# Twelve load slots in the first stage, and 48 modulation tiles as rows in four column groups of TensorE

## What was changed

The ring of slots has 12 slots for the first stage's chunks and tiles, and 8 from the first MLP on. The 16 KB per partition that this takes lay unused between `wh` and `h`. TensorE takes 48 tiles, 16 each of sc1, sh1 and sh2, in six pairs of four consecutive tiles that alternate with four of VectorE. For a tile on TensorE the stationary operand is its silu column copied 32 times (`silu32`), the moving one the tile's 512 columns, and the four tiles of a quad go to four groups of 32 columns of the array, so to four groups of 32 PSUM partitions. VectorE then adds the two PSUM banks of a half, scaled by 1/32, to the accumulator (`fold`), and the sum over the partitions comes after that. All modulation vectors now load the tiles of the first 1024 columns before those of the second. The g1 tiles of VectorE stand in other places: four, then three, ahead of the loop over the eight Fourier groups, one in its first pass, four in each of the next six, none in the last.

```diff
+FIRST = 12
-PE_MOD = dict(sc1=(2, 5, 8, 11, 13, 16, 18, 21, 24, 27), sh1=(3, 7, 11, 15, 19, 23), sc2=(), sh2=(3, 5, 8, 11, 14, 17, 20, 23, 25, 28))
+QUAD = 4
+QP = P // QUAD
+PE_QUADS = tuple(n for n in range(32) if n // QUAD % 2 == 0)
+PE_MOD = dict(sc1=PE_QUADS, sh1=PE_QUADS, sh2=PE_QUADS)
...
-        O_RAW, O_WH = 0, 32 * KB
+        O_WH, O_RAW = 0, 32 * KB
...
-        raw = at("raw", [P, RAW, MODC], F32, O_RAW)
+        raw = at("raw", [P, FIRST, MODC], F32, O_RAW)
-        wl = at("wl", [P, RAW, 2, GC], F32R, O_RAW)
+        wl = at("wl", [P, FIRST, 2, GC], F32R, O_RAW)
...
+        silu32 = const("silu32", [P, KT, QP], F32)
...
-            return m + C_OFF
+            return m - CH * G_ML1 + C_ML1
+        LAST_USE = [max(range(s, C_ML1, FIRST)) for s in range(FIRST)]
+        FIRST_USES = [len(range(s, C_ML1, FIRST)) for s in range(FIRST)]
         def slot_of(cc):
-            return cc % RAW, cc // RAW + 1
-        def mod_part(vec, n):
-            return (n % KT, n // KT) if vec == "sh2" else divmod(n, 2)
+            if cc < C_ML1:
+                return cc % FIRST, cc // FIRST + 1
+            s, n = (cc - C_ML1) % RAW, (cc - C_ML1) // RAW
+            return s, FIRST_USES[s] + n + 1
+        def mod_part(n):
+            return n % KT, n // KT
...
-        MOD_USES = [sum(1 for cc in MOD_AT if cc % RAW == s) for s in range(RAW)]
+        MOD_TILE = {mod_c(c0, n): (vec, n) for vec, c0 in (("sc1", C_SC1), ("sh1", C_MEM), ("g1", C_G1), ("sc2", C_FN), ("sh2", C_SH2))
+                    for n in range(MODN)}
+        def on_pe(cc):
+            vec, n = MOD_TILE[cc]
+            return n in PE_MOD.get(vec, ())
         def mod_used(cc):
-            return sem(f"mod_used{cc % RAW}"), sum(1 for o in MOD_AT if o % RAW == cc % RAW and o <= cc)
+            return sem("mod_pe" if on_pe(cc) else "mod_dve"), sum(1 for o in MOD_TILE if o <= cc and on_pe(o) == on_pe(cc))
...
             def load(cc, view):
-                s = cc % RAW
-                if cc - RAW in CHUNK_AT:
-                    sp.wait_ge(sem("chunk_used"), CHUNK_AT[cc - RAW] + 1)
-                elif cc >= RAW:
-                    sp.wait_ge(*mod_used(cc - RAW))
+                s, _ = slot_of(cc)
+                if cc - FIRST in CHUNK_AT:
+                    sp.wait_ge(sem("chunk_used"), CHUNK_AT[cc - FIRST] + 1)
+                elif cc >= FIRST:
+                    sp.wait_ge(*mod_used(cc - FIRST))
...
-                kt, half = divmod(n, 2)
+                kt, half = mod_part(n)
...
-                load(C_SH2 + n, mod_view(3, 2 * (n % KT) + n // KT))
+                load(C_SH2 + n, mod_view(3, n))
...
+                        sp.wait_ge(*mod_used(LAST_USE[i]))
...
-                return chunk_c(m) % RAW, m + 1
+                return slot_of(chunk_c(m))[0], m + 1
-            def mod_chunk(vec, c0, n, bank, start=False):
-                kt, half = mod_part(vec, n)
-                s, r = slot_of(mod_c(c0, n))
-                pe.wait_ge(sem(f"raw_landed{s}"), 16 * r)
-                for j in range(8):
-                    last = mm(ps[:, bank, 8 * half + j:8 * half + j + 1], raw[:, s, j * P:(j + 1) * P], siluc[:, kt:kt + 1],
-                              start=start and j == 0, stop=False, skip_group_check=True)
-                last.then_inc(mod_used(mod_c(c0, n))[0], 1)
-            def mod_sum(vec, c0, a, bank, halves=(0, 1)):
-                for half in halves:
-                    n = [n for n in range(MODN) if mod_part(vec, n)[1] == half and n not in PE_MOD[vec]][-1]
-                    pe.wait_ge(*mod_used(mod_c(c0, n)))
-                alone = not [n for n in PE_MOD[vec] if mod_part(vec, n)[1] in halves]
+            def mod_rows(vec, c0, n0, bank):
+                mine = [n for n in PE_MOD[vec] if n // KT == n0 // KT]
+                tiles = [(n % KT, mod_c(c0, n)) for n in range(n0, n0 + QUAD)]
+                for _, cc in tiles:
+                    s, r = slot_of(cc)
+                    pe.wait_ge(sem(f"raw_landed{s}"), 16 * r)
+                for col in range(2):
+                    for j, (kt, cc) in enumerate(tiles):
+                        last = mm(ps[j * QP:(j + 1) * QP, bank + col, :], silu32[:, kt, :],
+                                  raw[:, slot_of(cc)[0], col * GC:(col + 1) * GC], start=n0 == mine[0],
+                                  stop=n0 + QUAD - 1 == mine[-1], skip_group_check=True, tile_position=(0, j * QP))
+                        if col == 1:
+                            last.then_inc(mod_used(cc)[0], 1)
+            def mod_sum(a, bank, halves=(0, 1)):
-                    last = mm(ps[:, bank, kt:kt + 1], (acc[0], acc[1], acc2)[a][:, kt * P:(kt + 1) * P], ones[:, 0:1], start=alone, stop=True,
+                    last = mm(ps[:, bank, kt:kt + 1], (acc[0], acc[1], acc2)[a][:, kt * P:(kt + 1) * P], ones[:, 0:1], start=True, stop=True,
-            pe.wait_ge(sem("silu_ready"), 1)
-            for n in range(MODN):
-                if n in (4, 6, 8, 10):
-                    transposes(0, y, [(n - 4) // 2])
+            pe.wait_ge(sem("silu_ready"), 2)
+            for n in range(0, MODN, QUAD):
-                    mod_chunk("sc1", C_SC1, n, 2, n == PE_MOD["sc1"][0])
-            pe.wait_ge(sem("const_set"), 2)
-            mod_sum("sc1", C_SC1, 0, 2)
-            def sh1_chunks(m):
-                for n in (2 * m, 2 * m + 1):
-                    if n in PE_MOD["sh1"]:
-                        mod_chunk("sh1", C_MEM, n, 7, n == PE_MOD["sh1"][0])
+                    mod_rows("sc1", C_SC1, n, 2 * (n // KT))
+                if n == 0:
+                    transposes(0, y, [0, 1])
+                if n in (4, 8):
+                    transposes(0, y, [1 + n // 4])
+            def sh1_rows(m):
+                if m % 2 == 1 and 2 * m + 1 in PE_MOD["sh1"]:
+                    if m == CH + 1:
+                        pe.wait_ge(sem("rows_folded"), 3)
+                    mod_rows("sh1", C_MEM, 2 * m - 2, 6)
-                sh1_chunks(i)
+                sh1_rows(i)
+                if i == 2:
+                    pe.wait_ge(sem("const_set"), 2)
+                    pe.wait_ge(sem("rows_folded"), 2)
+                    mod_sum(0, 2)
-                sh1_chunks(CH + i)
+                sh1_rows(CH + i)
...
-            mod_sum("sh1", C_MEM, 1, 7)
+            pe.wait_ge(sem("rows_folded"), 4)
+            mod_sum(1, 7)
...
-            for n in (MODN - 2, MODN - 1):
+            for n in (KT - 1, MODN - 1):
...
-            mod_sum("sc2", C_FN, 1, 7)
-            pe.wait_ge(sem("evacuated"), G_ML1 - 1)
-            for n in range(MODN):
-                if n == KT:
-                    mod_sum("sh2", C_SH2, 2, 0, (0,))
+            for n in (KT - 1, MODN - 1):
+                pe.wait_ge(*mod_used(mod_c(C_FN, n)))
+            mod_sum(1, 7)
+            for n in range(0, MODN, QUAD):
+                if n == 0:
+                    pe.wait_ge(sem("evacuated"), G_ML1 - 1)
+                if n == KT:
+                    pe.wait_ge(sem("evacuated"), G_ML1)
-                    mod_chunk("sh2", C_SH2, n, 7 * (n // KT), n in (PE_MOD["sh2"][0], min(m for m in PE_MOD["sh2"] if m >= KT)))
-            mod_sum("sh2", C_SH2, 2, 7, (1,))
+                    mod_rows("sh2", C_SH2, n, 2 * (n // KT))
+                if n == KT + QUAD:
+                    pe.wait_ge(sem("rows_folded"), 5)
+                    mod_sum(2, 6, (0,))
+            pe.wait_ge(sem("rows_folded"), 6)
+            mod_sum(2, 7, (1,))
...
-                cc = chunk_c(m)
-                hi(m % CH, (cc % RAW, 16 * (cc // RAW + 1)), m - CH + 1 if m >= CH else None)
+                s, n = slot_of(chunk_c(m))
+                hi(m % CH, (s, 16 * n), m - CH + 1 if m >= CH else None)
...
-                lo(m % CH, chunk_c(m) % RAW, m + 1)
+                lo(m % CH, slot_of(chunk_c(m))[0], m + 1)
...
-                kt, half = mod_part(vec, n)
+                kt, half = mod_part(n)
...
+            def fold(vec, c0, half, a, bank):
+                dve.wait_ge(*mod_used(mod_c(c0, [n for n in PE_MOD[vec] if n // KT == half][-1])))
+                dve.wait_ge(*summed[vec, half])
+                t = (acc[0], acc[1], acc2)[a][:, half * MODC:(half + 1) * MODC].rearrange("p (b n) -> p b n", b=2)
+                V.scalar_tensor_tensor(out=t, in0=ps[:, bank:bank + 2, :], scalar=1.0 / QP, in1=t,
+                                       op0=ALU.mult, op1=ALU.add).then_inc(sem("rows_folded"), 1)
...
+            V.tensor_copy(silu32[:, :, :], siluc[:, :].rearrange("p (k o) -> p k o", o=1).to_broadcast([P, KT, QP])).then_inc(sem("silu_ready"), 1)
...
+                if n % KT == KT - 1:
+                    fold("sc1", C_SC1, n // KT, 0, 2 * (n // KT))
-                if m == 2:
+                if m % CH == CH - 1:
+                    fold("sh1", C_MEM, m // CH, 1, 6)
+                if m == 5:
...
-            for n in range(2):
+            for n in range(4):
...
-            for n in range(2, 4):
```

(33 more changed lines are left out.)

## What the kernel has to compute

```python
# first block (one layer, mixer 0)
silu_c = silu(c)                                          # (1, 2048)
sh1, sc1, g1, sh2, sc2, g2 = split(silu_c @ w_mod[0] + b_mod[0], 6)    # w_mod[0]: 2048 x 12288
h = rms_norm(x, norm_g[0, 0]) * (1 + sc1) + sh1
y = fourier_mix(h) @ fnet_w_out[0]                        # 2048 x 2048
x = x + g1 * rms_norm(y, norm_g[0, 1])
m = rms_norm(x, norm_g[0, 2]) * (1 + sc2) + sh2
x = x + g2 * rms_norm(square(relu(m @ w_mlp_in[0])) @ w_mlp_out[0], norm_g[0, 3])
# second block
mk, mv = split(rms_norm(mem, mem_norm_g) @ w_mem_kv, 2)   # 2048 x 1024; needs nothing of the first block
...                                                       # attention parts, w_in, w_out
x = x + square(relu(rms_norm(x, mlp_norm_g) @ w_up)) @ w_down
```

## Where the time went without the edit

| | |
|---|---|
| device time, median of three (lowest) | 2276.49 us (2273.33) |
| profiled execution: time, span | 2277.78 us, 2276.1 us |
| PE, PEld, DVE, ACT busy | 2189.6 (96%), 1887.8 (83%), 1371.3 (60%), 965.9 (42%) us |
| mean granted TensorE clock | 0.968 |
| DMA, mean over the span | 210 GB/s, 478.90 MB |

### Its profile

How to read it: one execution, slowest core, us unless ns; L and a number is a source line. 1 busy time by engine, 2 the same in 40 slices (tenths; PEclk the granted TensorE clock), 3 DMA queues, 4 the chain that set the end, 5 groups by cost and what they waited for, 6 DMA issues and landing times.

```text
span 2276.1 us, 31696 instructions
## 1 busy us (share of the span) xinstructions
PE 2189.6 (96%) x11849; PEld 1887.8 (83%) x11849; DVE 1371.3 (60%) x1338; ACT 965.9 (42%) x1124; POOL 47.5 (2%) x68
## 2 busy tenths in 40 slices
PE   6888989999999999999799999999999999999999
PEld 6866779888888888888788879988888888888887
DVE  6669886655565565665667544665554654555563
ACT  3133343444444344443443356654443443443342
POOL 0000010000000000001000000000000000000000
PEclk8889987999999999999899989999999999999999
DMA  9878988666767667667465544566666666666664
GB/s 379 308 286 282 356 304 300 204 218 210 212 210 222 206 212 221 205 217 221 130 187 148 146 113 130 177 189 184 191 194 189 188 190 191 185 192 191 186 188 153
DMA packets 219183, 478.90 MB, mean 210 GB/s; under 512 B 14708, under 2 KB 15084, under 8 KB 218336
## 3 DMA queue, kind: packets, MB, share of 16 engines
q1 hardware_dynamic: 211940, 450.98, 62.5%
q0 software_dynamic: 6192, 24.64, 3.4%
q10 hardware_dynamic: 972, 2.19, 0.3%
HBM read 472.50 MB, written 5.24 MB: 210 GB/s over the span
## 4 chain that ended last, share of the span: by engine, by line
PE 85%; DVE 6%; DMA 5%; ACT 2%; issue 2%; SPq 0%; DVEq 0%; ACTq 0%
PE ps L390 21%; PE ps L408 13%; PE ps L410 13%; PE ps L409 13%; PE ps L391 11%; PE ps L394 3%; PE ps L395 3%; PE ps L396 3%; DVE acc L1140 2%; DMA raw<-in_w_mod_dram 2%; PE ps L451 1%; DMA raw<-in_w_mem_kv_dram 1%; PE ps L432 1%; DMA raw<-in_w_in_dram 1%; DVE wl L1115 1%
## 5 line engine op out<-in xcount | busy, mean ns | idle before, releaser
L1115 DVE TENSOR_TENSOR wl<-raw,wh 128x1024 fp32r<-128x1024 f32 x688 | 812.1, 1221 | 353.1 <-ACT wh L797 352.2
L797 ACT ACTIVATE wh<-raw 128x1024 fp32r<-128x1024 f32 x688 | 701.1, 1054 | 607.6 <-DMA raw<-in_w_down_dram 162.8
L390 PE MATMUL ps<-xt,wh 128*128 128x512 f32 x2048 | 724.5, 399 | 0.0
L391 PE MATMUL ps<-xt,wl 128*128 128x256 f32 x2048 | 575.1, 281 | 0.0
L390 PEld LDWEIGHTS ps<-xt,wh 128*128 128x128 f32 x2048 | 385.8, 188 | 95.4
L408 PE MATMUL ps<-wh,u 128*128 128x512 f32 x1152 | 449.3, 390 | 0.0
L409 PE MATMUL ps<-wl,u 128*128 128x512 f32 x1152 | 448.2, 389 | 0.0
L410 PE MATMUL ps<-wh,u 128*128 128x512 f32 x1152 | 448.2, 389 | 0.0
L391 PEld LDWEIGHTS ps<-xt,wl 128*128 128x128 f32 x2048 | 387.6, 189 | 0.3
L408 PEld LDWEIGHTS ps<-wh,u 128*128 128x128 f32 x1152 | 216.2, 188 | 45.4 <-issue 0.5
L410 PEld LDWEIGHTS ps<-wh,u 128*128 128x128 f32 x1152 | 216.2, 188 | 45.0
(11 more groups left out here) (258 smaller groups left out, 1602.7 us busy)
## 6 DMA issues: line engine op xcount, KB each, us to landing
raw<-in_w_mod_dram SPq DMA_DIRECT2D x160, 512.0 KB, 6.2
raw<-in_w_mlp_in_dram SPq DMA_DIRECT2D x128, 512.0 KB, 3.7
raw<-in_w_mlp_out_dram SPq DMA_DIRECT2D x128, 512.0 KB, 4.6
raw<-in_w_up_dram SPq DMA_DIRECT2D x128, 512.0 KB, 3.7
raw<-in_w_down_dram SPq DMA_DIRECT2D x128, 512.0 KB, 3.8
raw<-in_w_in_dram SPq DMA_DIRECT2D x96, 512.0 KB, 3.8
raw<-in_fnet_w_out_dram SPq DMA_DIRECT2D x32, 512.0 KB, 5.3
slot<-in_w_mod_dram POOLq DMA_DIRECT2D x32, 512.0 KB, 4.9
```

Of the source, the lines that this page charges most:

```text
L390: mm(o, a, flat(xt[:, kt, :, :]), start=first, stop=end, skip_group_check=True)
L391: last = mm(o[:, 0:S], b, xt[:, kt, 0, :], start=False, stop=end, skip_group_check=True)
L797: A(flat(wh[:, i, :, :]), raw[:, landed[0], :], ACT.Copy).then_inc(sem("w_hi"), 1)
L1115: V.tensor_tensor(flat(wl[:, s, :, :]), raw[:, s, :], flat(wh[:, i, :, :]).bitcast(F32), ALU.subtract).then_inc(sem("w_lo"), 1)
```

## Forecast, written ahead of the run

The prediction took the DMA engines as the limit where 361 GB/s flow (share 0.97). Its terms, 5 (w_mem_kv), 4 (g1), 6 (fnet_w_out) and 5 us (sh2), sum to 20 us less: 2256 us, range 2236 to 2276.

## Measured

About level: a run takes 0.38% less time than it did.

The kernel with the change takes 2268.01 us (median of 20; lowest 2261.44) against 2275.85 us for the kernel before beside it: ratio 0.9962, 95% interval 0.9954 to 0.9970. That is 7.8 us less, where 20 us less were forecast; the time lies inside the range of 2236 to 2276 us. One of the 20 executions of the kernel before took 12169 us, which the median leaves aside.

A forecast was written before the change was run, and what follows sets the result against it.

The forecast's parts named there:

- only the start of the first MLP counts: First 371 of 2276 us: the change is worth by how much the first MLP starts earlier; 20 us in sum.
- the g1 stretch: Fourier loop, VectorE busy 51.75 of 55 us: slots give nothing, four g1 tiles fill idle time before it; 4 us less.
- the stretch of w_mem_kv: w_mem_kv and sh1 loading, 80 to 145 us: twelve slots lift 335 GB/s to near 361; 5 us less.
- fnet_w_out: Stretch with all three near their limits: four more tiles (2.1 MB) there at its start, at 361 GB/s; 6 us less.
- sh2: Stretch of sh2 loads at 300 GB/s, stalled by transposes and TensorE's pieces in line; 5 us less.
- The way to the other side: Column groups run serially, TensorE bounds sc1, sh1 and sh2: about 2315 us; chance of slower 0.06.

## Afterwards

### Why the prediction was wrong

**The outcome.** The kernel became 7.8 us faster (2275.85 to 2268.01 us, ratio 0.9962, 0.9954 to 0.9970), with 20 us forecast. Its main cause is the ring of twelve load slots: given to the kernel before with nothing else, it took 0.9947 of the time (0.9934 to 0.9960), 12 us less, and the first MLP began 13.0 us earlier. The rest of the change gave about 4 us of that back, most of it through the order of the g1 tiles: with the g1 tiles alternating between the halves of the accumulator again and all else as changed, the kernel took 0.9946 (0.9934 to 0.9957), as with the slots alone, and the first MLP began 3.4 us earlier than in the changed kernel. The four-tile turns on TensorE (it takes four tiles at once, one in each of four column groups), for which the code was rewritten, came out at nothing with twelve slots. The changed kernel with eight slots was slower than the one before, 1.0074 (1.0061 to 1.0087), 16 us, of which the order of the g1 tiles explains 2 to 4 us.

**Right within 3 to 4 us: only the start of the first MLP counts.** The first MLP begins at 362.7 instead of 370.9 us, 8.2 us earlier, and the median time fell by 7.8 us. The agreement is not that close everywhere: the two profiled executions differ by 5.0 us in their span (2276.1 and 2271.1 us, at a mean granted clock of 0.968 and 0.966), and two variants in another session, with turns of two tiles and with the sum of sc1 moved forward, had the MLP 9.1 and 8.5 us earlier and took 5.5 and 4.6 us less. What makes these differences is open.

**Wrong in sign: the g1 stretch.** The forecast was 4 us less, because four g1 tiles would move into VectorE's idle time ahead of the Fourier loop. It became 2.6 us more: from VectorE's step behind the last w_mem_kv chunk to TensorE's gate rows the changed kernel needs 73.3 us, the one before 70.7 us. This term alone is 6.6 of the 11.8 us that were missing at the start of the MLP. Ahead of the loop the tiles did fill the idle time: VectorE waited there for 2.41 and 2.57 us before and not at all after, the chain that ended last no longer goes through a store of the memory values (9.90 us before), and the first Fourier group ended 0.6 us sooner behind that step. It was three more tiles ahead of the loop and one in its first pass, though, not four, so 3.8 us of work by the forecast's own 1.28 us a tile. Behind that point 3.2 us were lost. Two things were overlooked.

First, the diff orders the tiles of g1 by halves. Each multiply-add reads and writes one half of the accumulator. In the old order two tiles in a row went to different halves; in the new one each waits until the one before has signalled that it has written. Four in a row took 5.44 us instead of 4.86, and a Fourier group 7.97 instead of 7.39 us. The same change put alone into the kernel before gave 5.44 us and 7.97 us too, with eight slots and no other difference, and cost it 0.11% (1.0011, 1.0002 to 1.0019). The price is (5.44 - 4.86) / 3 = 0.19 us for each tile that waits for its predecessor. VectorE was busy for 51.75 of 55 us in this stretch before, and so it went into the time. The Trainium skill, "VectorE: DVE Perf Modes", section "The DRAIN you can't avoid", says of eight copies in a row that a semaphore after each costs nothing extra. Here a semaphore follows each multiply-add in both orders; what costs 0.19 us each is to wait for the one directly before instead of the one before that.

Second, the four tiles of the last pass had cost next to nothing where they were. VectorE worked on them from 210.67 us while TensorE computed the last Fourier group, from 210.21 to 215.5 us, and the gate rows behind it waited only 0.22 us for them. After the move VectorE stands idle there for 5.55 us. With g1 alternating again the whole way, from the step behind the last w_mem_kv chunk to the gate rows, is 68.2 us, against 69.5 us with the slots alone: the move was worth about 1.3 us, not 4.

**Right in sign, the sizes off: the stretch of w_mem_kv.** The forecast took 361 GB/s, a mean over 71 us, as what the DMA can do and expected 5 us, although the kernel before moved 379 GB/s over its first 57 us; the change brought 3.6 us at the end of this stretch. With the slots alone it was 9.9 us (135.1 instead of 145.0 us), as the DMA then moved 401 to 403 GB/s in each 10 us from 100 to 130 us. Not seen was that a turn of four tiles keeps its slots until the fourth has landed and TensorE has come to it, while the one load queue goes in order: it waited for such turns for 22.3 us from 67 to 136 us, in four waits of up to 8.5 us. With turns of two, eight waits of 1.5 us at most, the stretch ended 4.1 us earlier. But the MLP began only 0.9 us earlier, and the kernel was no faster for it (0.9976, 0.9967 to 0.9985), so this wait alone is not what separates 8 from 20 us. Of the 4.1 us, 2.0 went into a wait of VectorE for the sum of sh1 on TensorE, and 0.8 into the first Fourier group, which TensorE ran at a mean granted clock of 0.52 instead of 0.64.

**Nearly right: fnet_w_out.** Forecast 6 us less; from the gate rows to the last y step it takes 94.4 instead of 99.1 us, 4.7 us less. The slots alone give the same 94.4 us. It is not independent of the stretch ahead of it: with g1 alternating again it takes 96.5 us.

**Mis-sized: sh2.** Forecast 5 us less; from the last y step to the MLP it takes 53.6 instead of 56.1 us, 2.5 us less. This is where the turns of four do help, but only together with the slots: with the slots alone this stretch is 58.9 us, with the changed kernel on eight slots 59.1 us. What remains is a new hole: the transposes (321.75 to 331.92 us, at a mean granted clock of 0.73) stand ahead of two turns on TensorE whose tiles already lie in the ring, their slots come free from 335.5 us on, and TensorE then waits 9.28 us for the tiles of the next turn:

```profile
333.57 3.64 PE L469 MATMUL ps<-raw,silu 128*32 128x512 f32 x32 [1.66 <-ACT x1t L951]
335.51 5.84 SPq L252 DMA_DIRECT2D raw<-in_w_mod_dram  x12
...
348.37 3.30 PE L469 MATMUL ps<-raw,silu 128*32 128x512 f32 x16 [9.28 <-DMA raw<-in_w_mod_dram]
```

**The way to the other side did not come.** It was that the column groups would run one after the other, and cost 14.7 us for four tiles at the half clock. Four tiles, 16 records, take 1.92 us at the full clock (2.4 GHz; at 98.03 us) and 3.64 us at the half one (1.2 GHz, granted clock 0.50; at 52.78 us), about a quarter of the serial price. The Trainium skill, "TensorE: Matmul & The Clock Gate", section "Part 3: Packing small matmuls — row/col tiling", says that matmuls in different tiles of the array run concurrently; the trace agrees, with 16 records of 592 to 617 ns in 1.92 us. But TensorE's 70.0 us for such tiles were not what the end waited for, and cutting them to 32.7 us showed no gain beside the slots.

### What to carry to other kernels

When a diff reorders tiles, look at every accumulator: two updates in a row to the same region wait for each other (0.19 us each here), and in a stretch in which that engine is the limit most of it shows. A faster way to use a buffer that has to wait for several buffers at once is paid in slots; give the ring the slots first, and time that alone. Before work is moved off the end of a loop, look whether another engine's last step already covers it.

### What the runs showed of the hardware

With the slots alone the DMA moved 401 to 416 GB/s in each 10 us window from 100 to 150 us, against the 361 GB/s at a share of 0.97 that the prediction took for the limit. The kernel before reached as much at its start, and the 361 GB/s were a mean over 71 us, from 245 to 316 us, with a slow beginning. Two windows of that kernel (us, PE, PEld, DVE, ACT, POOL, PEclk, DMA share, GB/s):

```profile
10.00:20.00 10.00, 3.98 (x18) 3.76 (x18) 2.71 (x11) 5.69 (x7) 0.00 (x0) 1.00 1.03 416
...
245.00:255.00 10.00, 10.00 (x44) 8.19 (x44) 7.92 (x8) 4.29 (x7) 0.00 (x0) 0.96 0.78 273
```

And four float32 matmuls with 32 output columns each, in four column groups, all with different moving data of 512 columns, share the array almost perfectly: 0.12 us a record against 0.45 us for the full-width ones in series, 3.75 times.
